# A two-layer decoder step in split fp32: key pages transposed in four row groups, and another order at the stage boundaries

**Profiler page.** One profiled execution on the slowest core, in us unless ns is written; L12 is line 12 of the kernel. 1 busy time (PEld: TensorE's weight loads), 2 busy tenths in 40 slices (PEclk: granted clock), 3 DMA queues, 4 the chain that ended last, 5 costly groups with the idle time before them and its releaser, 6 DMA issues.

```text
span 1390.8 us, 28659 instructions
## 1 busy us (share of the span) xinstructions
PE 1373.8 (99%) x11830; PEld 1305.6 (94%) x11830; DVE 843.1 (61%) x973; ACT 661.9 (48%) x677; POOL 144.8 (10%) x270
## 2 busy tenths in 40 slices
PE   8999999999999999999999999999999999999999
PEld 8999999999777999999999999989987789999999
DVE  6666555556648766665566664555665577666643
ACT  6454446434336564544455444463342464654432
POOL 1000000233233000000000000003423310000000
DMA  8556554787898555555555555547879945555552
GB/s 282 181 181 207 168 194 157 223 267 252 279 329 267 185 174 178 174 178 178 178 182 181 181 172 169 191 161 230 279 243 311 340 160 182 173 176 175 172 185 92
DMA packets 241281, 284.68 MB, mean 205 GB/s; under 512 B 8144, under 2 KB 223808, under 8 KB 241184
## 3 DMA queue, kind: packets, MB, share of 16 engines
q1 hardware_dynamic: 219600, 213.53, 48.2%
q0 software_dynamic: 21216, 69.49, 14.8%
q10 hardware_dynamic: 368, 0.31, 0.1%
HBM read 275.03 MB, written 8.26 MB: 204 GB/s over the span
## 4 chain that ended last, share of the span: by engine, by line
PE 85%; DVE 6%; ACT 4%; DMA 3%; issue 2%; POOLq 0%; POOL 0%; ACTq 0%; DVEq 0%
PE ps L804 24%; PE ps L806 24%; PE ps L805 24%; PE ps L973 4%; DVE w_lo L1374 2%; PE ps L983 2%; PE ps L1060 2%; ACT w_hi L536 2%; DMA kv<-in_cache_v 1%; DMA kv<-in_cache_k 1%; PE ps L959 1%; DVE xT L1383 1%; DMA stage<-in_x_sample 1%; ACT h_hi L545 1%; PE ps L1161 0%
## 5 line engine op out<-in xcount | busy, mean ns | idle before, releaser
L804 PE MATMUL ps<-h_hi,w_hi 128*128 128x288 f32 x2112 | 617.8, 293 | 4.0 <-DVE w_lo L1374 2.5
L805 PE MATMUL ps<-h_hi,w_lo 128*128 128x288 f32 x2112 | 604.0, 286 | 0.0
L806 PE MATMUL ps<-h_lo,w_hi 128*128 128x288 f32 x2112 | 604.0, 286 | 0.0
L1374 DVE TENSOR_TENSOR w_lo<-raw,w_hi 128x2048 fp32r<-128x2048 f32 (+1 forms) x195 | 438.1, 2247 | 205.7 <-ACT w_hi L536 205.7
L536 ACT ACTIVATE w_hi<-raw 128x2048 fp32r<-128x2048 f32 (+1 forms) x195 | 365.3, 1873 | 324.0 <-PE ps L806 320.7
L804 PEld LDWEIGHTS ps<-h_hi,w_hi 128*128 128x128 f32 x2112 | 399.2, 189 | 25.8 <-issue 20.1
L805 PEld LDWEIGHTS ps<-h_hi,w_lo 128*128 128x128 f32 x2112 | 399.4, 189 | 0.6
L806 PEld LDWEIGHTS ps<-h_lo,w_hi 128*128 128x128 f32 x2112 | 399.2, 189 | 0.0
L804 PE MATMUL ps<-arena,w_hi 128*128 128x288 f32 x704 | 201.6, 286 | 0.0
L805 PE MATMUL ps<-arena,w_lo 128*128 128x288 f32 x704 | 201.3, 286 | 0.0
L806 PE MATMUL ps<-arena,w_hi 128*128 128x288 f32 x704 | 201.3, 286 | 0.0
(11 more groups left out here) (227 smaller groups left out, 1317.2 us busy)
## 6 DMA issues: line engine op xcount, KB each, us to landing
raw<-in_w_ffn SPq DMA_DIRECT2D x103, 1024.0 KB, 5.3
raw<-in_w_in SPq DMA_DIRECT2D x44, 1024.0 KB, 6.8
kv<-in_cache_k POOLq DMA_DIRECT2D x128, 256.0 KB, 3.9
kv<-in_cache_v POOLq DMA_DIRECT2D x128, 256.0 KB, 5.1
raw<-in_w_ffn SPq DMA_DIRECT2D x32, 896.0 KB, 4.9
raw<-in_w_o SPq DMA_DIRECT2D x8, 1024.0 KB, 5.2
raw<-in_w_pr SPq DMA_DIRECT2D x8, 512.0 KB, 3.6
raw<-in_w_pa SPq DMA_DIRECT2D x8, 512.0 KB, 5.1
```

Source lines behind the costliest of these rows:

```text
L804: pe.matmul(out, w, x, start=start, stop=False)
L805: pe.matmul(out, wl, x, start=False, stop=False)
L806: return pe.matmul(out, w, xl, start=False, stop=stop)
L1374: dve.tensor_tensor(w_lo[:, at, 0:n], raw[:, at, 0:n], w_hi[:, k % 2, 0:n].bitcast(F32), ALU.subtract)\
```

**Old kernel.**

| what | value |
|---|---|
| median of 3 runs | 1397.89 us (1396.79 to 1398.16) |
| the profiled execution: own time, span | 1392.51 us, 1390.8 us |
| granted TensorE clock, of full speed | 1.00 |
| busy: PE, PEld, DVE, ACT, POOL | 1373.8, 1305.6, 843.1, 661.9, 144.8 us |
| busy, share of the span | 99%, 94%, 61%, 48%, 10% |
| chain that ended last, by engine | PE 85%, DVE 6%, ACT 4%, DMA 3%, issue 2% |
| of it, the transposes of the key pages (L973) | 4% |
| of it, the scores on them (L983) | 2% |

**Task.**

```python
def decoder_layer(x, attend, retain, ...):
    x = x + 0.5 * swiglu(rmsnorm(x, g_ffn1), w1_ffn1, w3_ffn1, w2_ffn1)
    h = rmsnorm(x, g_mix)
    z = h @ w_in
    qa, ka, va, qr, kr, vr, gr, gate_a, gate_r = jnp.split(z, np.cumsum(SPLITS)[:-1], axis=-1)
    ...
    oa = attend(qa, ka, va).reshape(B, S, W_A)
    ...
    o_r, s_new = retain(qr, kr, vr)
    o_r = head_groupnorm(o_r, gn_gain, gn_bias).astype(x.dtype) * jax.nn.silu(gr)
    merged = jax.nn.sigmoid(gate_a) * (oa @ w_pa) + jax.nn.sigmoid(gate_r) * (o_r @ w_pr)
    x = x + merged @ w_o
    x = x + 0.5 * swiglu(rmsnorm(x, g_ffn2), w1_ffn2, w3_ffn2, w2_ffn2)
    return x, ka, va, s_new
def moba_sample(q, k_new, v_new, cache_k_l, cache_v_l, page_table):
    k_past = cache_k_l[page_table].reshape(Bd, past, H, Dh)
    ...
```

**Change tried.** A unit's keys are transposed in one go ahead of its first quarter. Each 128 by 128 block is cut into four pieces of 32 rows, one for each row group of the array, with the identity's 32 by 32 diagonal block as the moving operand; the four pieces go to four different banks (2 to 5). That is 64 transposes for a unit in place of 16, with 32 moving columns in place of 128. ScalarE copies two banks and VectorE the other two, 1024 columns in one instruction each, in place of two instructions of 512. Token rows use one bank and one part in each unit (u = 3 to 15), where three parts used three banks in one unit; the number of their transposes stays. GpSimd's order of page loads and stores follows that.

At the boundaries, the second slab of the next stage is split in two halves, one before and one behind the last activations (`hi_slab_half`, `lo_slab_half`), in the last piece of an FFN with a successor and before the second FFN. The multiplication that sums the squares (`sums`) goes into the middle of a half slab instead of its end. In the FFN loop ScalarE rounds a slab ahead of the SiLU. At the end of the program, 24 multiplications whose result nobody reads (L1316) are gone. Not shown are the counts of signals, the order of GpSimd's loads, one swap of `merge_hi(DP - 1)` with `hi_slab(WO + 1)`, and VectorE's counterpart of the split slab.

```diff
         kT = work[:, :, :].rearrange("p s (j n) -> p s j n", j=4)
+        kT_rows = work[:, :, :].rearrange("p s (m g t) -> p s g m t", m=16, g=4)
...
+                def hi_slab_half(n, half):
+                    if half == 0:
+                        at, before = slot(layer, n)
+                        act.wait_ge(raw_loaded[at].sem, raw_loaded[at].after(0, before + 1))
+                        act.wait_ge(slab_used.sem, slab_used.after(layer, n - 1))
+                    cols, at = slice(half * 4 * CW, half * 4 * CW + 4 * CW), slot(layer, n)[0]
+                    act.activation(w_hi[:, n % 2, cols], raw[:, at, cols], ACT.Copy).then_inc((hi_done if half else half_hi).sem, 1)
                 def rms(r, i, g0, of=layer):
...
                             i = t * 2 + b
+                            hi(t, first_up + 2 * b + 3)
                             up_silu(f, i, b)
-                            hi(t, first_up + 2 * b + 3)
                             up_hi(f, i, b)
...
                         hi_slab(first_down + 3 * DP)
+                        hi_slab_half(first_down + 3 * DP + 1, 0)
                         rms_next(DP - 1)
-                        hi_slab(first_down + 3 * DP + 1)
+                        hi_slab_half(first_down + 3 * DP + 1, 1)
                         rms_square(r + 1, DP - 1)
...
-                def k_transposed(u, half):
-                    if half == 0:
-                        act.wait_ge(sc_done.sem, sc_done.after(layer, u - 1))
-                    act.wait_ge(kv_used.sem, kv_used.after(layer, 2 * u + half + 1))
-                    act.activation(kT[:, u % 2, 2 * half, :], ps[:, 4, :], ACT.Copy).then_inc(kt_act.sem, 1)
-                def token_rows(rows, tr, tok):
+                def k_transposed(u):
+                    act.wait_ge(sc_done.sem, sc_done.after(layer, u - 1))
+                    act.wait_ge(kv_used.sem, kv_used.after(layer, 2 * u + 2))
+                    act.activation(kT_rows[:, u % 2, 0:2], ps[:, 2:4, :].rearrange("p g (m t) -> p g m t", m=16), ACT.Copy)\
+                       .then_inc(kt_act.sem, 1)
+                def token_rows(tr, tok, t):
+                    rows = P if t < 2 else TS
                     act.wait_ge(tr_done.sem, tr_done.after(layer, tr))
-                    act.activation(tok[:, 0:2, :], ps[:, 2:4, :], ACT.Copy)
-                    act.activation(tok[0:rows, 2, :], ps[0:rows, 7, :], ACT.Copy).then_inc(tok_act.sem, 1)
+                    act.activation(tok[0:rows, t, :], ps[0:rows, 7, :], ACT.Copy).then_inc(tok_act.sem, 1)
...
                 for u in range(2 * N_PAGES):
-                    k_transposed(u, 0)
+                    k_transposed(u)
+                    if 3 <= u < 6:
+                        token_rows(u - 2, k_tok, u - 3)
+                    if 6 <= u < 9:
+                        token_rows(u - 2, v_tok, u - 6)
                     if u % 2 == 0:
                         hi_slab(ZIN + 6 + u // 2)
-                    k_transposed(u, 1)
-                    if u == 3:
-                        token_rows(TS, 1, k_tok)
-                    if u == 5:
-                        token_rows(TS, 2, v_tok)
                     if u == 11:
                         sample_exp(0)
-                    if u == 14:
-                        token_rows(P, 4, vr_tok)
+                    if u == 15:
+                        token_rows(10, vr_tok, 0)
+                act.wait_ge(tr_done.sem, tr_done.after(layer, 11))
+                act.activation(vr_tok[:, 1:3, :], ps[:, 4:6, :], ACT.Copy).then_inc(tok_act.sem, 1)
...
                 rms_square(2, 2)
+                hi_slab_half(UP2 + 1, 0)
                 rms(2, 3, G_FFN2)
-                hi_slab(UP2 + 1)
+                hi_slab_half(UP2 + 1, 1)
                 rms_square(2, 3)
...
                                       hi[:, k0 + k, :], lo[:, k0 + k, :], start and k == 0, stop and k == chunks - 1)
+                        if between and k == chunks // 2:
+                            between()
                     if t == 1:
...
                     slab_by_chunks(first, 0, h_hi, h_lo, h_done, 4 * r)
-                    half_slab(0, first + 1, 0, 2, h_hi, h_lo, 0, KC)
+                    def sums():
+                        pe.wait_ge(rms_acc.sem, rms_acc.after(layer, r + 1))
+                        pe.matmul(ps[:, 7, 0:T], ones, squares[:, 0, :], start=True, stop=True).then_inc(rms_sum.sem, 1)
+                    half_slab(0, first + 1, 0, 2, h_hi, h_lo, 0, KC, between=sums if layer + r else None)
                     if layer == 0 and r == 0:
                         pe.transpose(ps[:, 6, 0:DEPTH * GL], gain_rows[:, :], ident[0:DEPTH * GL, 0:DEPTH * GL]).then_inc(gains_tr.sem, 1)
-                    pe.wait_ge(rms_acc.sem, rms_acc.after(layer, r + 1))
-                    pe.matmul(ps[:, 7, 0:T], ones, squares[:, 0, :], start=True, stop=True).then_inc(rms_sum.sem, 1)
+                        sums()
                     half_slab(0, first + 1, 1, 2, h_hi, h_lo, 0, KC)
...
-                def token_major(zc, copies=None):
+                def token_major(zc, t, bank, copies=None):
+                    rows = TS if t == 2 and copies is None else P
                     for c in range(4):
-                        for t in range(2):
-                            pe.transpose(ps[:, 2 + t, c * P:(c + 1) * P], z[:, zc + c, t * P:(t + 1) * P], ident)
-                        if copies is None:
-                            last = pe.transpose(ps[0:TS, 7, c * P:(c + 1) * P], z[:, zc + c, SEQ:T], ident)
-                        else:
-                            last = pe.transpose(ps[:, 7, c * P:(c + 1) * P], copies[:, c, :], ident)
-                    last.then_inc(tr_done.sem, 1)
-                def transposes(u, half):
-                    pe.wait_ge(kv_loaded[u % 2][half].sem, kv_loaded[u % 2][half].after(layer, u // 2 + 1))
-                    pe.wait_ge(kt_act.sem, kt_act.after(layer, 2 * u + half))
-                    pe.wait_ge(kt_dve.sem, kt_dve.after(layer, 2 * u + half))
-                    for j in range(2):
+                        src = z[:, zc + c, t * P:min(t * P + P, T)] if t < 2 or copies is None else copies[:, c, :]
+                        last = pe.transpose(ps[0:rows, bank, c * P:(c + 1) * P], src, ident)
+                    return last
+                def transposes(u):
+                    pe.wait_ge(kt_act.sem, kt_act.after(layer, u))
+                    pe.wait_ge(kt_dve.sem, kt_dve.after(layer, u))
+                    for j in range(4):
+                        if j % 2 == 0:
+                            pe.wait_ge(kv_loaded[u % 2][j // 2].sem, kv_loaded[u % 2][j // 2].after(layer, u // 2 + 1))
                         for c in range(4):
-                            last = pe.transpose(ps[:, 4 + j, c * P:(c + 1) * P], kv[:, u % 2, 2 * half + j, c * P:(c + 1) * P], ident)
-                    last.then_inc(kv_used.sem, 1)
+                            for g in range(4):
+                                rows, col = slice(32 * g, 32 * g + 32), 32 * (4 * j + c)
+                                last = pe.transpose(ps[:, 2 + g, col:col + 32], kv[rows, u % 2, j, c * P:(c + 1) * P], ident[rows, rows])
+                        if j % 2:
+                            last.then_inc(kv_used.sem, 1)
-                    pe.wait_ge(kt_act.sem, kt_act.after(layer, 2 * u + 2))
-                    pe.wait_ge(kt_dve.sem, kt_dve.after(layer, 2 * u + 2))
+                    pe.wait_ge(kt_act.sem, kt_act.after(layer, u + 1))
+                    pe.wait_ge(kt_dve.sem, kt_dve.after(layer, u + 1))
                     pe.wait_ge(sc_read.sem, sc_read.after(layer, u))
...
                     m, t = 5 + u // 2, u % 2
-                    transposes(u, 0)
+                    transposes(u)
                     quarter(m, t, 0)
-                    transposes(u, 1)
-                    quarter(m, t, 1)
-                    scores(u)
                     if u == 2:
...
                         last.then_inc(new_scores.sem, 1)
-                    if u == 3:
-                        pe.wait_ge(new_read.sem, new_read.after(layer, 1))
-                        token_major(ZK)
-                    if u == 5:
+                    if 3 <= u < 6:
+                        if u == 3:
+                            pe.wait_ge(new_read.sem, new_read.after(layer, 1))
+                        else:
+                            pe.wait_ge(tok_act.sem, tok_act.after(layer, u - 3))
+                        token_major(ZK, u - 3, 7).then_inc(tr_done.sem, 1)
+                    if 6 <= u < 9:
                         pe.wait_ge(z_done.sem, z_done.after(layer, evicted(6)))
-                        pe.wait_ge(tok_act.sem, tok_act.after(layer, 1))
-                        token_major(ZV)
-                    if u == 10:
+                        pe.wait_ge(tok_act.sem, tok_act.after(layer, u - 3))
+                        token_major(ZV, u - 6, 7).then_inc(tr_done.sem, 1)
```

(111 more changed lines are left out.)

**After the run.** Change in run time: -1.5%.

The changed kernel takes 1373.65 us (median of 4 runs, 1372.92 to 1376.73) against 1397.99 us before (4 runs, 1396.79 to 1398.16): 24.3 us less by the medians, whose ratio is 0.983. The ratio on record for the fast runs is 0.9848 (95% interval 0.9833 to 0.9863), which is 19 to 23 us. Between the two profiled executions the gain is 19.5 us (spans 1390.8 and 1371.3 us).

The account below looks back on a forecast made before the run. TensorE was taken to bound the kernel, busy 99% of the span at full clock. Pieces 16, one burst fewer 2, boundaries 2, less 3 for faster units, make 17 us less: 1381 us, between 1364 and 1397.

Parts of the forecast that it names:

- The mechanism put forward: Key transposes: weight loads of 32-row pieces on different row groups overlap; 64 of them cover 2.5 us.
- The price of a piece: Key transposes on TensorE: 20 ns a piece, 1.3 us a unit against 1.8 us; 16 us less over 32 units.
- The lower bound: Key transposes: a set of four pieces can't be faster than one load, some 59 ns; 0.94 us a unit.
- the middle between the bounds: Key transposes: the estimate of 20 ns a piece, between 0.94 us and at most about 1.7 us a unit.
- The strongest way to be slower: Key transposes: pieces don't overlap as scores do; 39 ns each, 2.5 us a unit, 1418 us; slower 0.15.
- The cost of faster units: Key stages: units follow faster with the DMA already busy, and one copy comes later than two; 3 us taken off.
- the rate of the transfers: Page loads in the key stages: DMA already 70 to 80% busy while units follow faster; part of the 3 us.
- the later copies: Copies of transposed keys: one of 1024 columns comes later than two of 512; part of the 3 us.
- One run of transposes in a unit in place of two: Key transposes on TensorE: one burst fewer in each unit may give another 2 us.
- The row of the first wait: TensorE's waits tied to copies of 512 columns, 2.8 us today; cited for the risk of one later 1024-column copy.
- The boundaries: TensorE's waits for w_lo and h_lo at boundaries, 3.1 + 0.7 us in all; 2 us counted as gain.
- The unread multiplications: End of TensorE's program: they lie beside the last store, so nothing is counted.

Follow-up runs that it names:

- the first experiments: Changed kernel with whole blocks, old boundaries, unread multiplications put back, or pieces group by group: 1385.5, 1377.8, 1373.86, 1374.92 us; kernel before on that chip 1394.0 us.

**Why the prediction was right on the time, and where its steps missed.**

The forecast was 17 us less, 1381 us; measured were 24.3 us less, 1373.65 us. Direction and main cause were right. Several terms of the sum had another size and one was missing, and that the sum came as near as it did is in part luck: a gain of 2 us that didn't come and a cost that was 3 us larger stand against some 6 us of ended waits that weren't in it.

- **The main cause is the cutting of the transposes into pieces for four row groups, and it is worth about 12 us.** With whole 128 by 128 transposes put back and all else of the change kept, the kernel took 1385.5 us; with the pieces (and only the unread multiplications of before added), 1373.9 us on the same chip. The mechanism put forward, that weight loads of different row groups overlap, is shown: with all 64 pieces of a unit taken from one row group, into the same four banks, the spacing rose from 15.8 to 64 ns and the time to 1522.8 us. The Trainium skill's page "TensorEngine Tiling (Array Packing)" says under Key Properties that different tiles can run weight loads and multiplications in parallel; by this factor of four the trace agrees.
- **The price of a piece: 20 ns forecast, 15.8 ns measured.** The lower bound worked out from the length of a 128-column load (59 ns for a set of four, 14.8 a piece) was the better guide than the middle between the bounds; a group takes a piece every 64 ns. A plain unit fell from 5.85 to 5.27 us, 0.58 us where 0.5 was forecast.
- **The strongest way to be slower, 39 ns a piece, was misread from its row.** The row's 64 weight loads come in eight runs of eight, and 39 ns is busy time over count, with a latency of 182 ns in each run. The spacing in it is (2.5/8 - 0.182)/7 = 19 ns, so that the row never spoke for 39 ns; the pieces, in runs of 64, hardly pay the latency.
- **The cost of faster units: 3 us forecast, about 6 us measured.** The pieces alone could give 32 x 0.58 = 18.6 us, and gave 12. In the changed kernel the intervals between units hold, beyond a plain one, 3.9 us in one unit of layer 2 and some 2 us in layer 1, and the first unit of either layer gains 0.4 us less than a plain one; the kernel with whole blocks has none of this. The forecast looked for it in the rate of the transfers and in the later copies. The copies cost those 0.4 us: the first unit's scores start at 249.46 us, right behind VectorE's copy, which ends at 249.37. The 3.9 us are 2.0 us of waiting for pages and, behind it, 3.3 us at a granted clock of 0.50, the level of 1.2 GHz, which cost about 1.7 us more (an estimate). Ahead of the late loads stood GpSimd's sequence: a gap of 2.69 us within the loads for unit 8, two stores, and 3.28 us up to the loads for unit 9. With the stores moved behind all loads of keys, that unit's interval fell from 9.14 to 5.26 us and the clock stayed full there; the whole kernel took 1371.5 us, which can't be told from 1373.65. In other kernels with four row groups and the stores in the old place the interval took 6.2 to 8.9 us, so its size changes from one execution to the next. The idle time in layer 1 has no releaser in the profile; its cause stays open.
- **One run of transposes in a unit in place of two: 2 us forecast, nothing measured in plain units.** With whole blocks in one run a plain unit takes 5.85 us, as it did with two runs in the kernel before.
- **The term that the forecast didn't have: waits that the four banks and the new order of loads end, about 3 us a layer.** With whole blocks and the rest of the change, the first unit of a stage went from 6.35 to 4.78 us, since the second half of its transposes no longer waits for VectorE's copy out of the same two banks, and the ninth interval from 7.15 and 6.78 to 5.85 us, and another 0.36 us went in the twelfth. That banks and order of loads end them is read from the traces, and no run has one without the other. The row of the first wait (2.8 us in both layers, for VectorE's copy) was in the prediction, counted there as a risk of the change instead of a cost of the kernel before.
- **The boundaries: 2 us forecast, 1 to 4 us measured.** With their old order the kernel took 1377.8 us (1374.4 to 1379.8), and the trace shows 1.0 us. The waits for `w_lo` (the low part of the weights) that were counted as a gain did go, but new ones of 2.9 us in place of 0.6 came at W_o, at the slab whose rounding was put behind a merge; with the old order back they are 0.6 us.
- **The unread multiplications: nothing forecast; with them put back 1373.86 us.** Right as far as it can be measured.

Put together on the chip of the first experiments: 1394.0 to 1385.5 us (8.5) is the four banks, the order of loads, the boundaries and the end; 1385.5 to 1373.9 us (11.7) is the pieces, 18.6 less some 6 of waits and slow clock. Why the medians of the first comparison are 24 us apart and not 20 stays open: the kernel before took 1396.8 to 1398.2 us there, but 1392.5 us in its profiled execution and 1394.0 and 1394.9 us on the chips of the experiments.

**What to carry to other kernels.**

Transposes of fp32 blocks with 128 rows can be cut into four pieces of 32 rows, one for each row group and each into its own bank: here 64 pieces took 1.22 us where 16 whole blocks took 1.97. Spacings are read from long runs, (busy time of a run less the latency of its last) / (count less one), not from busy time over count. When TensorE's share of a stage shrinks, look next at the queue that issues the stage's loads: here a delay of 9.5 us between two units' loads cost nothing while a unit took 6.29 us, and up to 3.9 us when it took 5.71.

**What the runs showed of the hardware that was not expected.**

- A row group takes a piece (32 rows, 128 columns of weights, 32 moving columns) every 64 ns, and four groups together one every 15.8 ns. Groups of four pieces of the same row group, one group after the other, still run at 17.0 ns.
- Changing between whole-array multiplications and pieces costs little: from the start of the 64 pieces to that of the next multiplication it is 1.12 us (250.47 to 251.59), and 64 x 15.8 ns are 1.01. The Trainium skill's page "TensorEngine Tiling (Array Packing)" says under Key Properties that a change of the tiling mode drains TensorE; what the trace shows of it is this 0.1 us. The second multiplication behind the pieces follows the first after 0.23 us in place of 0.12, but behind whole-array transposes, in the kernel before, it does so after 0.21.
- With one row group only, the granted clock fell to 0.82 on average over the first stage of the keys, a mixture of its two levels, 2.4 and 1.2 GHz; before it fell the engine had done runs of pieces on a quarter of the array. It was 1.00 over 244 to 345 us of the changed kernel, where all four groups work.
- In layer 2 of the changed kernel the granted clock fell to 0.50 (1.2 GHz) over 974.6 to 977.9 us, after TensorE had waited 1.45 us for pages, done 32 pieces and waited 0.57 us more. With the old boundaries it waited 2.19 us in one piece at the same place, and the clock stayed at 1.00.
